# A hybrid decoder step: the sample queries as the stationary operand against the initial states

## The chip, the cores and the metric

The kernel runs on one core of a Trainium2 chip. The metric is the device time of one execution in microseconds (us). Times of an instruction and the granted clock of TensorE come from one profiled execution of the kernel, taken by the hardware profiler; a median over three unprofiled runs stands beside it. "2.4 GHz" and "1.2 GHz" are the two levels of TensorE's clock; the profile gives the granted clock as a share of the upper one.

## The reference, cut to what matters

One decoder layer has two branches with a common input projection and a common output projection: a gated linear recurrence (HGRN2, 8 heads, keys and values of 128) and a sliding-window attention. It is computed for a prompt (1 sequence of 1024 tokens) and for a sample (8 sequences, "batches", of 4 new tokens each, so 32 tokens). The change lies in the recurrence of the sample. For each head, with the initial state S of each batch (128 x 128) as an input:

```python
def hgrn2_chunk(S, q, k, v, logf):
    b = jnp.cumsum(logf, axis=1)
    ...
    att = jnp.einsum('bthk,bshk,btshk->bhts', q, k, decay)
    o = jnp.einsum('bhts,bshv->bthv', att, v) + jnp.einsum('bthk,bhkv->bthv', q * jnp.exp(b), S)
    b_last = b[:, -1]
    k_dec = k * jnp.exp(b_last[:, None] - b)
    S_new = jnp.exp(b_last)[..., None] * S + jnp.einsum('bshk,bshv->bhkv', k_dec, v)
    return S_new, o
```

The second term of `o` is what the change computes in another way: for each of the 8 batches, 4 decayed queries (q times exp(b), called `qI` in the kernel) times that batch's own 128 x 128 initial state (`s0` in the kernel). The state itself is then decayed and updated (`S_new`), which is an output. All data is float32.

## The kernel before

The kernel is one program of five instruction streams (TensorE, VectorE, ScalarE, GpSimd, and the DMA issues on SyncE) with semaphores written by hand. The class `Steps` numbers the steps of each engine in an order written out as lists of names (`products`, `squares_of_head`, `head_products` and so on); an engine waits for a step of another by its number, and each engine runs its own stream in order.

The normalised input (1056 tokens: 1024 of the prompt, 32 of the sample) is held in SBUF as a rounded part and a rest, and every projection block of 128 columns is computed in three slots of 352 tokens; a slot is 24 matmuls of 352 columns (`slot`, line 968), with the weights split likewise into `w_h` (ScalarE, line 630) and `w_l` (GpSimd, `split_lo`, line 558). The first slot of a block waits for both.

The heads of the recurrence are a loop of 8 rounds (the first and the last written out). In a head, TensorE interleaves the slots of the next head's blocks f, q, z and of its own block i with the recurrence: turning values and keys (line 1029), the products inside chunks (lines 1060 to 1076), the products `u` of keys and values for the state (line 1080), two slots of block q, then the outputs: `o0` and `o1` of the prompt (lines 1090 and 1092), and `os` of the sample (lines 1095 and 1098), a third slot of block q, the update `us` of the sample's states (line 1103), the first slot of block z, and then the mean of squares `ms` (lines 1109 and 1110), which waits for VectorE's step `so1`.

In `os`, one matmul writes the part inside the batch (line 1095), and then, for each batch, the state `s0[:, m, :]` is the stationary operand and 4 query columns move (line 1098). The profile counts two passes, each with its own weight load, for a float32 matmul, so line 1098 makes 16 passes in a head.

Beside TensorE, three streams matter for the change:

- GpSimd, in `head`: `split_lo` of two blocks, the products `v3`, `v_exp`, `split_lo(B(2))`; then it waits for TensorE's `os` and decays the states in place (`s0e`, line 581), and then follow `split_lo(B(3))`, which the first slot of block z needs, and, as the first step of the next round, `split_lo(B(0))` of the next head.
- VectorE, in `head`: the products, the copies of turned keys (`kt0`, `kt1`, `kts`), the chain of states (`s1` to `s8`, lines 1502 and 1509, which starts when `u0` is done), the masked products (`att0`, `att1`, `atts`), the exponents of the next head (lines 1419 to 1453), the first gated slot of q (`q0`, line 1402), the gated outputs (line 1521), the rests of the squares (line 1531), `q1`, the addition of `us` to the states (`so0`, `so1`, line 1537), and the further gates.
- ScalarE: exponentials, copies out of PSUM, sigmoids, the splits `w_h`, and the squares of the outputs (`squares`, lines 740 and 741), which wait for `o0`, `o1` and `os`.

After the heads follow the projections of the two branches, the attention and the output, which the change does not touch.

Of the kernel before, what the change touches and what calls it, by code (L numbers as in the profile page):

```python
# [32 lines left out]
ALU = mybir.AluOpType  # L33
ACT = mybir.ActivationFunctionType

P = 128
D = 1024
KT = D // P
SEQ = 1024
NB, DEC = 8, 4  # L40
# [51 lines left out]
def hybrid_step(nc, x_prompt, x_sample, state_hgrn, cache_k, cache_v, norm_in, w_in, lb_logits, a_gnorm,  # L92
# [23 lines left out]
    turned = ["vt0", "vt1", "vts", "v3_hi", "v3_hi2"]  # L116
    squares_of_head = ["sq0", "sh0", "sq1", "sh1", "sqs", "shs"]
    act = Steps([
# [16 lines left out]
    exponents = ["kf", "scan", "kDa", "kDs", "a64q", "a64k", "a32q", "a32k", "cs", "css", "xa", "xas", "xc"]  # L135
    products = ["kD", "m64q", "m64k", "m32q", "m32k", "dqm", "dkm", "qIm", "kt0", "kt1", "kts", "k3_hi", "k3_hi2", "k3_lo"]
    chain = [f"s{c}" for c in range(1, NC + 1)]
# [3 lines left out]
    dve = Steps([  # L141
        ("pro", ["par", "lbm", "lbd0", "lbd1", "lbs", "lbr", "lb", "oml", "noml", "mean"] + per_tile(["xn"], ["lo_a", "lo_b"])
         + ["att0", "atts0", "reset", "reset_p", "reset_s"]
         + exponents[:2] + ["q0"] + exponents[2:4] + ["q1"] + exponents[4:8] + ["q2"] + exponents[8:] + each_slot("z"), 1, 0),
# [14 lines left out]
    head_products = ["vt0", "vt1", "vts", "kt0", "kt1", "kts", "p0", "p1", "ps", "u0", "u1",  # L159
                     "o0", "o1", "os", "us0", "us1", "ms0", "ms1", "mss"]  # L160
    pe = Steps([
# [17 lines left out]
    with ctx:  # L179
        def sb(name, shape, dt=F32, where=ctx):  # L180
            return where.enter_context(nc.sbuf_tensor(name, shape, dt))
# [17 lines left out]
        ident = sb("ident", [P, P])  # L199
        mean_m = sb("mean_m", [P, P], F32R)  # L200
        par = sb("par", [P, 32])
        lb = sb("lb", [P, HEADS])
# [48 lines left out]
        k3 = sb("k3", [3 * NS, P], F32R, where=area)  # L251
        v3 = sb("v3", [3 * NS, P], F32R, where=area)
        area.close()

# [113 lines left out]
        span = lambda g: slice(g * W, (g + 1) * W)  # L368
        chunks = lambda a: a.rearrange("p (c t) -> p c t", c=NC)
        part = {"0": slice(0, 512), "1": slice(512, SEQ), "s": slice(SEQ, T)}  # L370
        half = lambda g: slice(g * 512, (g + 1) * 512)
# [181 lines left out]
        def _(g):  # L553
# [11 lines left out]
            def head(i):  # L565
# [13 lines left out]

                g.wait_ge(pe_done, pe.at(now, "os"))  # L580
                g.tensor_tensor(s0[:], s0[:], E[:, NC:NC + NB].rearrange("p (b o) -> p b o", o=1).to_broadcast([P, NB, P]),  # L581
# [38 lines left out]
        def _(a):  # L620
# [65 lines left out]
            def head(i):  # L686
# [49 lines left out]
                def squares():  # L736

                    for n, src in (("0", ps_e[:]), ("1", ps_c[:]), ("s", ps_d[:, 0:NS])):
                        a.wait_ge(pe_done, pe.at(now, f"o{n}"))
                        a.activation(vT[:, part[n]], src, ACT.Square).then_inc(act_done, act.tick(now, f"sq{n}"))  # L740
                        a.activation(sq_h[:, part[n]], src, ACT.Square).then_inc(act_done, act.tick(now, f"sh{n}"))
# [214 lines left out]
        def _(t):  # L956
# [63 lines left out]
            def head(i):  # L1020
# [64 lines left out]
                t.wait_ge(dve_done, dve.at(now, "atts"))  # L1085
                t.wait_ge(dve_done, dve.at(now, "qIm"))
                for n, bank in enumerate((ps_e, ps_c)):
# [5 lines left out]
                    mm.then_inc(pe_done, pe.tick(now, f"o{n}"))  # L1093
                t.wait_ge(s0_loaded, i * 16 + 16)
                nc.tensor.matmul(ps_d[:, 0:NS], v_tok[0:NS, NC, :], att_s[:, :], start=True, stop=True)
                for m in range(NB):
                    e = SEQ + DEC * m
                    mm = nc.tensor.matmul(ps_d[:, DEC * m:DEC * (m + 1)], s0[:, m, :], qI[:, e:e + DEC], start=False, stop=True, skip_group_check=True)  # L1098
                mm.then_inc(pe_done, pe.tick(now, "os"))
                gate_slot(2, "sf", (act_done, act), 2)  # L1100
# [251 lines left out]
        def _(v):  # L1352
# [18 lines left out]

            v.tensor_scalar(mean_m[:], ident[:], 0.0, 1.0 / P, ALU.mult, ALU.add).then_inc(dve_done, dve.tick(pr, "mean"))
            v.wait_ge(g_loaded, 16)
            for t in range(NC + 2):
# [16 lines left out]
            v.memset(att[:], 0.0).then_inc(dve_done, dve.tick(pr, "att0"))  # L1391
            v.memset(att_s[:], 0.0).then_inc(dve_done, dve.tick(pr, "atts0"))

            v.memset(reset[:], 1.0).then_inc(dve_done, dve.tick(pr, "reset"))
# [64 lines left out]
            def head(i):  # L1459
# [4 lines left out]
                def need(steps, sem_, name):  # L1464
                    v.wait_ge(sem_, steps.at(now, name))

                def done(name):
                    return dve.tick(now, name)
# [17 lines left out]
                for n, bank in enumerate((ps_c, ps_d)):  # L1486
                    need(pe, pe_done, f"kt{n}")
                    v.tensor_copy(k_tok[:, 4 * n:4 * n + 4, :], bank[:].rearrange("p (c v) -> p c v", c=4)).then_inc(dve_done, done(f"kt{n}"))
                need(pe, pe_done, "kts")
                v.tensor_copy(k_tok[0:NS, NC, :], ps_e[0:NS, P:2 * P]).then_inc(dve_done, done("kts"))  # L1490
# [281 lines left out]
```

## Time and profile before

| | us |
|---|---|
| median of 3 runs (1328.01 to 1328.28) | 1328.07 |
| the profiled execution, its own time | 1327.93 |
| its span from the first to the last instruction | 1326.1 |
| TensorE busy in the span (97%) | 1290.7 |
| VectorE busy (45%) | 593.1 |
| ScalarE busy (39%) | 516.7 |
| GpSimd busy (20%) | 260.7 |

The mean granted clock of TensorE is 0.986 of full speed. The busy time of an engine is summed over the whole span, in which stages follow each other that have different limits; a busy TensorE may also be at its lower clock or in passes that move few columns. So the rows shown further down are taken from one head, the second of eight, and compared with other heads where these differ.

### The profile page before, as it was taken

The numbers are of one execution on the slowest core, as the hardware profiler recorded it, in microseconds if no ns is written. First come the engines' busy times: TensorE is split into PE (matmuls) and PEld (weight loads), VectorE is DVE, ScalarE is ACT, GpSimd is POOL, SyncE is SP. The second block draws the span as 40 slices with busy tenths as digits, with TensorE's granted clock in tenths as the row PEclk, the third lists the DMA queues.
The fourth block names the chain that finished last, engine by engine and source line by source line (L and its number), as shares of the span: only waits on it lengthen the run. The fifth ranks groups of instructions, "written<-read, shape, count | busy, mean of one in ns | idle before, by whom it ended". The sixth has DMA issues, their size and how long they took to land.

```text
span 1326.1 us, 23484 instructions
## 1 busy us (share of the span) xinstructions
PE 1290.7 (97%) x9148; PEld 1224.2 (92%) x9148; DVE 593.1 (45%) x1237; ACT 516.7 (39%) x1019; POOL 260.7 (20%) x119
## 2 busy tenths in 40 slices
PE   4999999999999999999999999999999999999998
PEld 4999999999999999999999989889888899999885
DVE  6646657474746465600000155555555202345122
ACT  6453635445353535611111354555454324114111
POOL 0222221221322222212222201111110111342000
PEclk9999999999999999999999999999999899999999
DMA  6212121302021221111112211111100312241331
GB/s 197 66 33 66 35 64 34 79 18 79 24 73 47 66 65 35 46 50 47 47 47 52 69 33 32 32 32 32 32 16 1 106 32 64 56 104 32 114 127 38
DMA packets 136750, 73.61 MB, mean 56 GB/s; under 512 B 37185, under 2 KB 133138, under 8 KB 136690
## 3 DMA queue, kind: packets, MB, share of 16 engines
q1 hardware_dynamic: 136706, 72.99, 20.0%
q8 instruction: 31, 0.51, 0.2%
q14 instruction: 13, 0.11, 0.0%
HBM read 63.77 MB, written 10.22 MB: 56 GB/s over the span
## 4 chain that ended last, share of the span: by engine, by line
PE 54%; DVE 4%; issue 1%; ACT 0%; DVEq 0%; ACTq 0%
PE pj L968 36%; PE pj L984 3%; PE pj L1331 3%; DVE scores L1620 2%; PE ps_e L1208 1%; PE ps_a L1331 1%; PE ps_e L1331 1%; PE ps_d L1208 1%; PE ps_a L1169 1%; PE ps_c L1331 1%; PE ps_d L1331 1%; PE ps_b L1331 1%; DVE scores L1610 1%; PE ps_c L1196 1%; PE ps_a L1196 1%; PE ps_b L1196 1%
## 5 line engine op out<-in xcount | busy, mean ns | idle before, releaser
L968 PE MATMUL pj<-xn_h,w_h 128*128 128x352 f32 x1704 | 564.6, 331 | 4.5 <-DVE xn_l L1387 1.9
L968 PE MATMUL pj<-xn_h,w_l 128*128 128x352 f32 x1704 | 553.5, 325 | 0.0
L968 PE MATMUL pj<-xn_l,w_h 128*128 128x352 f32 x1704 | 553.0, 325 | 0.0
L558 POOL TENSOR_TENSOR w_l<-w_raw,w_h 128x1024 fp32r<-128x1024 f32 x82 | 203.2, 2477 | 695.9 <-ACT w_h L630 695.9
L968 PEld LDWEIGHTS pj<-xn_h,w_h 128*128 128x128 f32 x1704 | 325.3, 191 | 13.3 <-issue 3.4
L968 PEld LDWEIGHTS pj<-xn_l,w_h 128*128 128x128 f32 x1704 | 325.6, 191 | 0.2
L968 PEld LDWEIGHTS pj<-xn_h,w_l 128*128 128x128 f32 x1704 | 325.3, 191 | 0.0
L630 ACT ACTIVATE w_h<-w_raw 128x1024 fp32r<-128x1024 f32 x82 | 86.4, 1054 | 114.4 <-PE pj L968 100.1
L1568 DVE TENSOR_TENSOR mg<-sg,pj 128x352 f32 (+1 forms) x24 | 12.4, 521 | 151.9 <-PE pj L968 150.4
L835 ACT ACTIVATE scores<-scores,stat 128x256 f32<-128x256 f32 (+1 forms) x128 | 61.4, 480 | 0.0
L968 PE MATMUL pj<-hl_l,w_h 128*128 128x352 f32 x168 | 54.2, 323 | 0.0
L968 PE MATMUL pj<-hl_h,w_l 128*128 128x352 f32 x168 | 54.2, 323 | 0.0
L968 PE MATMUL pj<-hl_h,w_h 128*128 128x352 f32 x168 | 54.0, 321 | 0.0
L1402 DVE TENSOR_TENSOR zs<-zs,pj 128x352 f32<-128x352 f32 x24 | 12.5, 521 | 78.2 <-ACT zs L661 78.2
L581 POOL TENSOR_TENSOR s<-s,E 128x1024 f32<-128x1024 f32 x8 | 15.2, 1899 | 158.0 <-PE ps_d L1098 158.0
L661 ACT ACTIVATE zs<-pj 128x352 f32<-128x352 f32 x24 | 11.2, 465 | 86.3 <-PE pj L968 86.3
L949 ACT ACTIVATE y_sq<-y_o 128x1024 f32<-128x1024 f32 (+1 forms) x9 | 9.5, 1060 | 79.6 <-DVE y_o L1711 79.6
L1407 DVE TENSOR_TENSOR xn_l<-hb,xn_h 128x1056 fp32r<-128x1056 f32 x8 | 10.3, 1303 | 64.1 <-ACT xn_h L669 64.1
L661 ACT ACTIVATE sg<-pj 128x352 f32<-128x352 f32 x24 | 10.9, 465 | 66.7 <-PE pj L968 66.7
L1610 DVE TENSOR_SCALAR scores<-scores,stat 128x256 f32<-128x256 f32 (+1 forms) x128 | 35.5, 341 | 1.1
L661 ACT ACTIVATE zb<-pj 128x352 f32<-128x352 f32 x24 | 10.4, 463 | 63.3 <-DVE hb L1647 38.3
L1531 DVE TENSOR_TENSOR sq_l<-vT,sq_h 128x512 fp32r<-128x512 f32 (+1 forms) x24 | 33.6, 1451 | 0.0
(362 smaller groups left out, 2006.9 us busy)
## 6 DMA issues: line engine op xcount, KB each, us to landing
w_raw<-in_w_in_dram SPq DMA_DIRECT2D x132, 256.0 KB, 3.4
x_t<-in_x_prompt_dram SPq DMA_DIRECT2D x8, 512.0 KB, 9.4
s<-in_state_hgrn_dram SPq DMA_DIRECT2D x8, 512.0 KB, 4.2
out_dram<-s SPq DMA_DIRECT2D x8, 512.0 KB, 3.2
w_raw<-in_w_pa_dram SPq DMA_DIRECT2D x16, 256.0 KB, 3.0
w_raw<-in_w_pb_dram SPq DMA_DIRECT2D x16, 256.0 KB, 4.4
wo_raw<-in_w_out_dram SPq DMA_DIRECT2D x8, 512.0 KB, 3.8
x_o<-in_x_prompt_dram SPq DMA_DIRECT2D x8, 512.0 KB, 4.2
```

The source lines that it names most:

```text
L558: g.tensor_tensor(w_l[p][:], w_raw[p][:], w_h[p][:].bitcast(F32), ALU.subtract).then_inc(w_lo_ready, 1)
L630: a.activation(w_h[p][:], w_raw[p][:], ACT.Copy).then_inc(w_hi_ready, 1)
L661: a.activation(out[:, span(g)], pj[g][:, 0:W], ACT.Sigmoid).then_inc(act_done, act.tick(where, f"{name}{g}"))
L835: a.activation(scores[:, u, keys], scores[:, u, keys], ACT.Exp, bias=stat[:, 1, u:u + 1], accum_out=stat[:, 3, u:u + 1]).then_inc(act_done ...
L968: mm = nc.tensor.matmul(pj[g][:, 0:W], w[:, kt, :], x[:, kt, span(g)], start=(kt == 0 and m == 0), stop=(kt == KT - 1 and m == 2))
L984: mm = nc.tensor.matmul(pj[g][:, 0:W], w[:, kt, :], x[:, kt, span(g)], start=(kt == 0 and m == 0), stop=(kt == KT - 1 and m == 2))
L1196: mm = nc.tensor.transpose(bank[:, o:o + P], scores[:, 2 * n + h, w * P:(w + 1) * P], ident[:, :])
L1208: mm = nc.tensor.matmul(bank[rows_h, o:o + P], v_tk[:, n - 1 + w, rows_h], PT[:, n % 3, 2 * h + w, :], start=(w == 0 or n == 0), stop=(w = ...
L1331: mm = nc.tensor.matmul(bank_of(n, m)[0:r, :], x[:, kt, cols], wo_rhs(m, lo, kt), start=(kt == 0 and i == 0), stop=(kt == KT - 1 and i == 2))
L1531: tt(sq_l[:, part[n]], vT[:, part[n]], sq_h[:, part[n]].bitcast(F32), ALU.subtract).then_inc(dve_done, done(f"sl{n}"))
L1610: v.tensor_scalar(target[:, u, keys(u)], target[:, u, keys(u)], st[:, 4, u:u + 1], None, ALU.mult).then_inc(dve_done, dve.tick(now, f"n{u}"))
L1620: v.tensor_tensor_reduce(out=scores[:, u, lo:2 * P], in0=bank[:, o + lo:o + 2 * P], in1=bias[:, h, lo:2 * P], scale=1.0, scalar=-3e38, op0 ...
```

## The change

For each head VectorE copies the sample's decayed queries into a new tile `qIx` (128 x 8 x 32): slice m is zero but for the four columns of batch m. It is zeroed once in the prologue. The copy stands between `kt1` and `kts`. On TensorE, a new step `osr` ahead of `o0` takes slice m of `qIx` as the stationary operand (32 columns) and moves the state `s0[:, m, :]` (128 columns); batches 0 to 3 go to four groups of 32 rows of PSUM, and batches 4 to 7 are added to them. ScalarE copies the 128 x 128 result to SBUF (`os_sb`), ahead of its first square. After `o1`, a matmul with `os_sb` as the stationary operand and `ident4`, four 32 x 32 unit matrices on top of each other, as the moving one adds the four groups and turns them, on top of the part of line 1095. GpSimd's `s0e` waits for `osr` in place of `os`. The wait for the loaded states moves with `osr`. Three small additions in VectorE's prologue build `ident4`.

```diff
--- before.py
+++ after.py
@@ -114,7 +114,7 @@
     norms = ["rl0", "rl1", "rls", "rx"]
     exponentials = ["v0", "ebl", "ebs", "xkD", "v1", "x64", "x32", "v2", "xdq", "xdk", "xqI"]
     turned = ["vt0", "vt1", "vts", "v3_hi", "v3_hi2"]
-    squares_of_head = ["sq0", "sh0", "sq1", "sh1", "sqs", "shs"]
+    squares_of_head = ["osr", "sq0", "sh0", "sq1", "sh1", "sqs", "shs"]
     act = Steps([
         ("pro", ["lb0", "lb1"] + per_tile(["ss", "ln", "rstd"], ["hi_a", "hi_b"]) + each_slot("sf") + ["lnf"]
          + each_slot("sigq") + each_slot("sigz"), 1, 0),
@@ -133,14 +133,14 @@
         ("out", [f"{s}{t}" for t in range(NC + 1) for s in ("ss", "ln", "rs")], 1, 0),
     ])
     exponents = ["kf", "scan", "kDa", "kDs", "a64q", "a64k", "a32q", "a32k", "cs", "css", "xa", "xas", "xc"]
-    products = ["kD", "m64q", "m64k", "m32q", "m32k", "dqm", "dkm", "qIm", "kt0", "kt1", "kts", "k3_hi", "k3_hi2", "k3_lo"]
+    products = ["kD", "m64q", "m64k", "m32q", "m32k", "dqm", "dkm", "qIm", "kt0", "kt1", "qIx", "kts", "k3_hi", "k3_hi2", "k3_lo"]
     chain = [f"s{c}" for c in range(1, NC + 1)]
     masked = ["att0", "att1", "atts"]
     gated_head = ["gate0", "gate1", "gates", "sl0", "sl1", "sls"]
     merged = [f"{s}{n}" for n in range(2 * SLOTS) for s in "gm"]
     dve = Steps([
-        ("pro", ["par", "lbm", "lbd0", "lbd1", "lbs", "lbr", "lb", "oml", "noml", "mean"] + per_tile(["xn"], ["lo_a", "lo_b"])
-         + ["att0", "atts0", "reset", "reset_p", "reset_s"]
+        ("pro", ["par", "lbm", "lbd0", "lbd1", "lbs", "lbr", "lb", "oml", "noml", "mean", "i4a", "i4b", "i4c"] + per_tile(["xn"], ["lo_a", "lo_b"])
+         + ["att0", "atts0", "qIx0", "reset", "reset_p", "reset_s"]
          + exponents[:2] + ["q0"] + exponents[2:4] + ["q1"] + exponents[4:8] + ["q2"] + exponents[8:] + each_slot("z"), 1, 0),
         ("head", ["ha"] + products + chain + masked + exponents + ["q0"] + gated_head
          + ["q1", "so0", "so1", "q2"] + each_slot("z"), HEADS - 1, 1),
@@ -157,7 +157,7 @@
         ("out", [f"{s}{t}" for t in range(NC + 1) for s in ("ya", "yb", "yn")], 1, 0),
     ])
     head_products = ["vt0", "vt1", "vts", "kt0", "kt1", "kts", "p0", "p1", "ps", "u0", "u1",
-                     "o0", "o1", "os", "us0", "us1", "ms0", "ms1", "mss"]
+                     "osr", "o0", "o1", "os", "us0", "us1", "ms0", "ms1", "mss"]
     pe = Steps([
         ("pro", ["par"] + [f"{s}{t}" for t in range(NC + 1) for s in ("xa", "xb")], 1, 0),
         ("head", head_products, HEADS - 1, 0),
@@ -198,6 +198,7 @@
         kT = sb("kT", [P, T])
         ident = sb("ident", [P, P])
         mean_m = sb("mean_m", [P, P], F32R)
+        ident4 = sb("ident4", [P, NS])
         par = sb("par", [P, 32])
         lb = sb("lb", [P, HEADS])
         oml = sb("oml", [P, HEADS])
@@ -250,6 +251,9 @@
 
         k3 = sb("k3", [3 * NS, P], F32R, where=area)
         v3 = sb("v3", [3 * NS, P], F32R, where=area)
+
+        qIx = sb("qIx", [P, NB, NS], where=area)
+        os_sb = sb("os_sb", [P, P], where=area)
         area.close()
 
 
@@ -367,6 +371,7 @@
         sp_out = st_prompt[0, 0].rearrange("h k v -> k h v")
         span = lambda g: slice(g * W, (g + 1) * W)
         chunks = lambda a: a.rearrange("p (c t) -> p c t", c=NC)
+        own_batch = lambda a: a.rearrange("p m (b t) -> p (m b) t", t=DEC)[:, 0:NB * NB:NB + 1, :]
         part = {"0": slice(0, 512), "1": slice(512, SEQ), "s": slice(SEQ, T)}
         half = lambda g: slice(g * 512, (g + 1) * 512)
         by_head = lambda a, k: a.rearrange("p (k n h) -> p k h n", h=2, n=QU // 2)[:, k, :, :]
@@ -577,7 +582,7 @@
                                 ALU.mult).then_inc(pool_done, pool.tick(now, "vexp"))
                 split_lo(B(2))
 
-                g.wait_ge(pe_done, pe.at(now, "os"))
+                g.wait_ge(pe_done, pe.at(now, "osr"))
                 g.tensor_tensor(s0[:], s0[:], E[:, NC:NC + NB].rearrange("p (b o) -> p b o", o=1).to_broadcast([P, NB, P]),
                                 ALU.mult).then_inc(pool_done, pool.tick(now, "s0e"))
                 split_lo(B(3))
@@ -735,6 +740,8 @@
 
                 def squares():
 
+                    a.wait_ge(pe_done, pe.at(now, "osr"))
+                    a.activation(os_sb[:], ps_d[:, P:2 * P], ACT.Copy).then_inc(act_done, act.tick(now, "osr"))
                     for n, src in (("0", ps_e[:]), ("1", ps_c[:]), ("s", ps_d[:, 0:NS])):
                         a.wait_ge(pe_done, pe.at(now, f"o{n}"))
                         a.activation(vT[:, part[n]], src, ACT.Square).then_inc(act_done, act.tick(now, f"sq{n}"))
@@ -1083,7 +1090,12 @@
                 gate_slot(2, "sf", (act_done, act), 1)
 
                 t.wait_ge(dve_done, dve.at(now, "atts"))
-                t.wait_ge(dve_done, dve.at(now, "qIm"))
+                t.wait_ge(dve_done, dve.at(now, "qIx"))
+                t.wait_ge(s0_loaded, i * 16 + 16)
+                for m in range(NB):
+                    j = m % 4
+                    mm = nc.tensor.matmul(ps_d[NS * j:NS * (j + 1), P:2 * P], qIx[:, m, :], s0[:, m, :], start=(m < 4), stop=(m >= 4))
+                mm.then_inc(pe_done, pe.tick(now, "osr"))
                 for n, bank in enumerate((ps_e, ps_c)):
                     for j in range(4):
                         c = 4 * n + j
@@ -1091,12 +1103,9 @@
                         if c:
                             mm = nc.tensor.matmul(bank[:, j * P:(j + 1) * P], S[:, c - 1, :], qI[:, c * P:(c + 1) * P], start=False, stop=True)
                     mm.then_inc(pe_done, pe.tick(now, f"o{n}"))
-                t.wait_ge(s0_loaded, i * 16 + 16)
-                nc.tensor.matmul(ps_d[:, 0:NS], v_tok[0:NS, NC, :], att_s[:, :], start=True, stop=True)
-                for m in range(NB):
-                    e = SEQ + DEC * m
-                    mm = nc.tensor.matmul(ps_d[:, DEC * m:DEC * (m + 1)], s0[:, m, :], qI[:, e:e + DEC], start=False, stop=True, skip_group_check=True)
-                mm.then_inc(pe_done, pe.tick(now, "os"))
+                t.wait_ge(act_done, act.at(now, "osr"))
+                nc.tensor.matmul(ps_d[:, 0:NS], v_tok[0:NS, NC, :], att_s[:, :], start=True, stop=False)
+                nc.tensor.matmul(ps_d[:, 0:NS], os_sb[:, :], ident4[:, :], start=False, stop=True).then_inc(pe_done, pe.tick(now, "os"))
                 gate_slot(2, "sf", (act_done, act), 2)
                 t.wait_ge(pool_done, pool.at(now, "vexp"))
                 for n, bank in enumerate((ps_a, ps_b)):
@@ -1370,6 +1379,10 @@
             v.tensor_scalar(noml[:], lb[:], 1.0, -1.0, ALU.mult, ALU.add).then_inc(dve_done, dve.tick(pr, "noml"))
 
             v.tensor_scalar(mean_m[:], ident[:], 0.0, 1.0 / P, ALU.mult, ALU.add).then_inc(dve_done, dve.tick(pr, "mean"))
+            tt(ident4[:], ident[:, 0:NS], ident[:, NS:2 * NS], ALU.add).then_inc(dve_done, dve.tick(pr, "i4a"))
+            for j, step in ((2, "i4b"), (3, "i4c")):
+                v.wait_ge(dve_done, dve.at(pr, "i4a" if j == 2 else "i4b"))
+                tt(ident4[:], ident4[:], ident[:, NS * j:NS * (j + 1)], ALU.add).then_inc(dve_done, dve.tick(pr, step))
             v.wait_ge(g_loaded, 16)
             for t in range(NC + 2):
                 if t <= NC:
@@ -1390,6 +1403,7 @@
             v.wait_ge(pe_done, pe.at(pr, f"xb{NC}"))
             v.memset(att[:], 0.0).then_inc(dve_done, dve.tick(pr, "att0"))
             v.memset(att_s[:], 0.0).then_inc(dve_done, dve.tick(pr, "atts0"))
+            v.memset(qIx[:], 0.0).then_inc(dve_done, dve.tick(pr, "qIx0"))
 
             v.memset(reset[:], 1.0).then_inc(dve_done, dve.tick(pr, "reset"))
             v.wait_ge(dve_done, dve.at(pr, "reset"))
@@ -1486,6 +1500,8 @@
                 for n, bank in enumerate((ps_c, ps_d)):
                     need(pe, pe_done, f"kt{n}")
                     v.tensor_copy(k_tok[:, 4 * n:4 * n + 4, :], bank[:].rearrange("p (c v) -> p c v", c=4)).then_inc(dve_done, done(f"kt{n}"))
+                need(dve, dve_done, "qIm")
+                v.tensor_copy(own_batch(qIx[:]), qI[:, SEQ:T].rearrange("p (b t) -> p b t", b=NB)).then_inc(dve_done, done("qIx"))
                 need(pe, pe_done, "kts")
                 v.tensor_copy(k_tok[0:NS, NC, :], ps_e[0:NS, P:2 * P]).then_inc(dve_done, done("kts"))
                 need(dve, dve_done, "kts")
```

## Rows read from the trace of the kernel before

**Rows 1.** Timeline, TensorE, second head: start us, us, line, out<-in, count, [idle before].
```profile
166.69 0.61 PE L1090 MATMUL ps_e<-att,v_tok 128*128 128x128 f32 x4
...
169.81 0.39 PE L1092 MATMUL ps_c<-qI,S 128*128 128x128 f32 x2
170.13 0.40 PE L1095 MATMUL ps_d<-att_s,v_tok 32*128 32x32 f32 x2
170.46 1.95 PE L1098 MATMUL ps_d<-qI,s 128*128 128x4 f32 x16
172.27 0.41 PE L968 MATMUL pj<-xn_h,w_h 128*128 128x352 f32 x1
...
177.33 0.40 PE L968 MATMUL pj<-xn_h,w_h 128*128 128x352 f32 x1 [0.53 <-POOL w_l L558]
```

**Rows 2.** Windows of TensorE in heads 2, 3, 8: us, busy (matmuls), granted clock, DMA.
```profile
172.27:175.68 3.41, 3.41 (x23) 1.00 0.00 0
233.14:236.55 3.41, 3.41 (x13) 0.50 0.00 0
...
540.34:543.75 3.41, 3.41 (x13) 0.50 0.00 0
```

**Rows 3.** Timeline, TensorE, first matmul of `ms` in heads 1, 2, 7, 8.
```profile
120.57 0.40 PE L1109 MATMUL ps_a<-sq_h,mean_m 128*128 128x512 f32 x1
181.27 0.40 PE L1109 MATMUL ps_a<-sq_h,mean_m 128*128 128x512 f32 x1
...
488.49 0.39 PE L1109 MATMUL ps_a<-sq_h,mean_m 128*128 128x512 f32 x1
547.39 0.50 PE L1109 MATMUL ps_a<-sq_h,mean_m 128*128 128x512 f32 x1 [1.21 <-DVE s L1537]
```

**Rows 4.** Windows of TensorE: lines 1065, 1069; lines 1263, 1264 (groups of 32 rows).
```profile
151.83:152.86 1.03, 1.03 (x98) 1.00 0.00 0
1038.93:1040.04 1.11, 1.10 (x64) 1.00 1.18 284
```

**Rows 5.** Timeline, GpSimd, second head.
```profile
172.49 1.90 POOL L581 TENSOR_TENSOR s<-s,E 128x1024 f32<-128x1024 f32 x1 [19.79 <-PE ps_d L1098]
...
177.86 2.40 POOL L558 TENSOR_TENSOR w_l<-w_raw,w_h 128x1024 fp32r<-128x1024 f32 x1 [0.67 <-ACT w_h L630]
```

**Rows 6.** Timeline, VectorE, second head.
```profile
149.50 3.28 DVE L1492 CAST k<-k_tok 32x128 fp32r<-32x128 f32 x1
...
158.36 0.29 DVE L1502 COPY S<-ps_c 128x128 f32<-128x128 f32 x1 [5.02 <-PE ps_c L1080]
...
165.89 1.23 DVE L1430 TENSOR_TENSOR kD<-b 128x1024 f32<-128x1024 f32 x1
...
167.13 0.69 DVE L1439 TENSOR_TENSOR d<-b 128x512 f32<-128x512 f32 x1
...
171.85 0.51 DVE L1402 TENSOR_TENSOR q<-q,pj 128x352 f32<-128x352 f32 x1
...
173.76 4.08 DVE L1531 TENSOR_TENSOR sq_l<-vT,sq_h 128x512 fp32r<-128x512 f32 x3
...
178.79 0.67 DVE L1537 TENSOR_TENSOR s<-s,ps_b 128x512 f32<-128x512 f32 x1
```

**Rows 7.** Timeline, GpSimd and VectorE, in the prologue.
```profile
51.70 2.87 POOL L558 TENSOR_TENSOR w_l<-w_raw,w_h 128x1024 fp32r<-128x1024 f32 x1 [9.55 <-ACT w_h L630]
...
52.71 2.95 DVE L1430 TENSOR_TENSOR kD<-b 128x1024 f32<-128x1024 f32 x1
```

**Rows 8.** Timeline, ScalarE, second head: a square, a weight split.
```profile
168.45 0.60 ACT L740 ACTIVATE vT<-ps_e 128x512 f32<-128x512 f32 x1 [4.92 <-PE ps_e L1092]
...
176.73 1.05 ACT L630 ACTIVATE w_h<-w_raw 128x1024 fp32r<-128x1024 f32 x1
```

**Rows 9.** Waits: who waited for whom, us in total, times, longest.
```profile
DVE k L1419 <- ACT b L675: 6.5, 1, 6.5
...
DVE x_n L1380 <- DMA g_row<-in_norm_in_dram: 2.5, 1, 2.5
```

## The prediction

> **What bounds the kernel now.** The first view is the page's busy time, in the table above: TensorE is busy for 97% of the span, and no other engine for half of it. So the time is that of TensorE's stream, and what matters is how fast its passes follow each other, where it waits, and which clock it has. The second view is the timeline of one head [rows 1]. From the last pair of passes of line 1092 (169.81, two passes of 0.113 us, so free at 170.04) to the first matmul of the next slot (172.27) the sample's outputs take 2.23 us. The 16 passes of line 1098 follow each other by (172.27 - 170.46) / 16 = 0.113 us although each moves only four columns; the passes of 128 columns around them have the same spacing. The same rows show a wait: the first slot of block z comes at 177.33 after 0.53 us of waiting for GpSimd's weights.
>
> The third view is the granted clock by windows [rows 2]. In the second head the slot behind the four-column passes has 23 matmuls in 3.41 us at 2.4 GHz. In the third head only 13 fit into the same time: the clock is at 1.2 GHz, and it fell right behind the four-column passes. The rows show the first and the last of six such heads, the third to the eighth; in the first two it did not fall. A fall costs 10 matmuls of (181.27 - 177.33) / 24 = 0.164 us, so 1.6 us. The first matmul of `ms` marks the heads [rows 3]: 60.70 us from the first to the second, and (488.49 - 181.27) / 5 = 61.44 us for each of the next five. A fall thus makes a head 0.74 us longer and not 1.6, since it swallows the wait for GpSimd and VectorE's finished work is simply met later.
>
> **What the change takes from TensorE.** The new `osr` has 16 passes of 128 columns on 32 stationary columns. If the four groups did not overlap, they would take 16 x 0.113 = 1.81 us; if they overlap fully, a quarter, 0.45 us. The nearest rows are forms with groups of 32 rows [rows 4]: 98 passes, nearly all of 32 columns, in 1.03 us, and 64 passes, half of 128 and half of 32 columns, in 1.11 us, where 32 wide ones in a row alone would take 3.6 us. So the groups run side by side. With all of the 1.11 us laid on the wide ones, 16 take 0.56 us, which I use. To this I add two changes of form at 0.09 us (170.04 to 170.13 in [rows 1]): 0.74 us. At the old place line 1095 stays (170.04 to 170.46, 0.42 us) with two turning passes (0.23 us). Sum 1.39 us against 2.23 us: TensorE is 0.84 us ahead per head. Without four-column passes I expect no fall of the clock there. If TensorE alone set the end, this would be a clear gain.
>
> **What it sets off.** GpSimd waited 19.79 us for `os` and started `s0e` at 172.49; `split_lo(B(3))` follows, and the next head's at 177.86, which took 2.40 us [rows 5]. Now `s0e` is released by `osr`, at about 166.69 + 0.74 + 0.2 = 167.6. What VectorE does then is in [rows 6]: from the chain of states at 158.36 (released by TensorE) to the end of `so1` at 179.46 its instructions follow without a gap, 21.1 us. At 167.13 it is in line 1439, and up to `q0` (171.85) it runs lines 1439 to 1453, all on SBUF alone.
>
> The price of such a meeting is in [rows 7]: line 1430 took 2.95 us beside a `split_lo`, and 1.23 us alone [rows 6]. Of 1.86 us side by side it lost 1.72, or 92%: VectorE's instruction stands still while GpSimd's runs. Line 1531 shows it in the head itself [rows 6]: three instructions took 4.08 us; two of the same 128 x 512 form cost 0.69 us each alone (line 1439) and the small one fits beside them, so 1.38 us. Before, the head thus lost 2.70 us. The Trainium skill says why not all lines suffer: "GPSIMD Engine Reference", Specifications, has GpSimd's SBUF interfaces shared with VectorE, with contention for VectorE instructions in a two-port mode or with two SBUF inputs. By that rule all of lines 1439 to 1453 stand still, and the sum below holds; the rows show it for 1430 and 1531, and no row shows 1439 beside GpSimd. The rule speaks against this change.
>
> After the change, `s0e` (1.90 us) and `split_lo` (2.40 us) fall wholly into lines 1439 to 1453: 4.30 x 0.92, about 3.9 us. Then `q0` ends at 172.36 + 3.9 = 176.26. TensorE reaches the first slot of block z at 177.33 - 0.53 - 0.84 = 175.96 (GpSimd's weights are long there), waits for `q0`, and is ready for `ms` 3.94 us later, at 180.2.
>
> Line 1531 now begins at 173.76 + 3.9 = 177.66. ScalarE's split of the next block comes 0.84 us earlier than 176.73 and takes 1.05 us [rows 8], so GpSimd's third instruction runs from 177.02 to 179.42 and holds line 1531 for 1.76 x 0.92 = 1.6 us; before, it ran beside `q1` and `so0`, which read PSUM. So `so1` ends at 179.46 - 2.70 + 3.9 + 1.6 = 182.26, and `ms` starts at 182.3 instead of 181.27. Bounds of the 5.5 us held: nothing, or all of 4.30 + 2.40 = 6.7 us. Behind `ms` TensorE finds q1 and q2 ready and goes on as before.
>
> What costs nothing: the copy into `qIx` stands before the chain of states, where VectorE idles 5.02 us [rows 6]; even held as long as line 1492 (3.28 us) it fits, and without that cover it would cost up to 3.3 us. ScalarE's copy into `os_sb` falls into its 4.92 us of idle before the first square [rows 8]; uncovered, about 0.6 us. The additions for `ident4` stand where VectorE waits 2.5 us for a load, the zeroing of `qIx` ahead of a wait of 6.5 us for ScalarE [rows 9]. The wait for loaded states moves 3.4 us ahead of a load that is a head old. SP issues the store of the states after `so1`, 2.8 us later than before (182.26 against 179.46); the next loads of weights wait in SP's queue behind it, and are needed about 9 us later.
>
> **The sum**, against the profiled execution (1327.93 us; the median is 0.14 above). Without a fall every head takes 60.70 + 1.0 = 61.7 us. First `ms`: 1.0 later. Six heads to the seventh `ms`: 6 x 61.7 = 370.2 against 488.49 - 120.57 = 367.9, so 2.3 later. Last head: it has no exponents, `so1` waits there for TensorE's `us`, and TensorE gains 0.84 and a fall of 1.6, so 2.4 earlier. Together 0.9 us later.
>
> There remains the clock. TensorE now stands idle from 180.2 to 182.3, 2.1 us, nearly as long as the 2.23 us that brought falls before. So falls may come at `ms`, each 1.6 us that nothing swallows. In how many heads, no row says: before, six in a row, where all had the same length; one fall now makes the next head meet the clock at another point. I take one. 1327.93 + 0.9 + 1.6 = 1330.4, and 0.14 for the median: 1330.6 us, 0.2% above before. The measurement can tell about 0.2%, or 2.7 us, from no change, so this lies at its edge. The size of the hold may be off by 0.25 us a head, 1.8 us in seven: its own range is 1328.8 to 1332.4.
>
> **Rivals.** (a) VectorE is not held, or finds time elsewhere: then TensorE sets the end, `ms` comes at 175.96 + 3.94 = 179.9, 1.4 earlier, heads take 59.3 us; the seventh `ms` is 1.4 + 367.9 - 355.8 = 13.5 earlier, and the last head 2.4 more: 1312. It decides as soon as the holds stay under 3.1 us a head instead of 5.5. For it speaks that line 1439 is never seen held, against it [rows 7]. Chance 0.10. (b) Only the third hold is missing: `ms` at 180.7, heads 60.1 us: 1318. Chance 0.07. Both end on the faster side. (c) The groups don't overlap: TensorE is 0.41 us behind, GpSimd's third instruction starts at 178.27 and holds line 1531's second part for 2.2 us, `ms` at 182.9, heads 62.3 us: 7.5 later at the seventh `ms`, 1.2 back in the last head: 1334.4. [rows 4] speak against it. Chance 0.08. (d) The number of falls: none 1329.0 (chance 0.18), one 1330.6 (0.32), two or three 1332.2 to 1333.8 (0.22), more 0.03.
>
> **The numbers.** Faster by over 0.2% are (a) and (b), 0.17. Within 0.2% (up to 1330.7) lie no fall and half of one fall, and some of the rest by the spread of the hold: 0.40. Slower 0.43. The range 1323 to 1336 leaves out (a), (b) and many falls, 0.2.
>
> **What would show it.** Right: four-column passes gone and 2.4 GHz behind `o1` in all heads; `s0e` near 167.6; line 1439 or 1440 at some 2.5 to 3 us; TensorE waiting for line 1402 and, by about 2 us, for line 1537 ahead of line 1109. Wrong: lines 1439 to 1453 at their old lengths beside GpSimd, `ms` released by TensorE, or `osr` over 1 us.

## The result and the profile after

The changed kernel takes 1333.1 us (median of 19 runs, 1328.92 to 1336.11) where the kernel before takes 1328.66 (19 runs, 1325.71 to 1330.2): a ratio of the means of 1.0028, interval 1.0021 to 1.0036. It is slower by 0.28%, a small difference, but its interval leaves out no change. The profiled execution took 1334.27 us with a span of 1332.5. TensorE is busy for less time than before (1281.8 us against 1290.7) and the kernel is longer, so more was lost in waiting than was saved in work. The line numbers of the kernel after are higher by 5 to 16: a slot is line 975, os became lines 1107 and 1108, `ms` is line 1118, VectorE's lines 1439 and 1440 are 1453 and 1454, 1531 is 1547, 1537 is 1553.

The page of the kernel after: busy time by engine, and the chain of work that ended last by engine and by line.

```profile
PE 1281.8 (96%) x9164; PEld 1208.3 (91%) x9164; DVE 611.9 (46%) x1249; ACT 517.9 (39%) x1027; POOL 260.7 (20%) x119
...
PE 81%; DVE 13%; issue 3%; ACT 2%; DMA 1%; DVEq 0%; SPq 0%; ACTq 0%
PE pj L975 59%; PE pj L991 3%; PE pj L1340 2%; DVE sq_l L1547 2%; DVE scores L1636 2%; DVE d L1453 2%; DVE d L1454 1%; PE ps_e L1217 1%; PE ps_a L1340 1%; PE ps_e L1340 1%; PE ps_d L1217 1%; PE ps_a L1178 1%; DVE S L1525 1%; DVE b L1437 1%; PE ps_c L1340 1%
```

The chain runs through VectorE's lines 1453, 1454 and 1547. Those three are the ones to look at. First TensorE, second head, the timeline that answers to [rows 1]:

```profile
167.34 0.32 PE L975 MATMUL pj<-xn_h,w_l 128*128 128x352 f32 x1
167.59 0.64 PE L1097 MATMUL ps_d<-s,qIx 128*32 128x128 f32 x16
168.16 0.71 PE L1102 MATMUL ps_e<-att,v_tok 128*128 128x128 f32 x4
...
171.39 0.39 PE L1104 MATMUL ps_c<-qI,S 128*128 128x128 f32 x2
...
172.04 0.41 PE L1108 MATMUL ps_d<-ident,os_sb 128*128 128x32 f32 x2
172.28 0.41 PE L975 MATMUL pj<-xn_h,w_h 128*128 128x352 f32 x1
...
177.29 0.40 PE L975 MATMUL pj<-xn_h,w_h 128*128 128x352 f32 x1 [0.46 <-DVE q L1416]
```

`osr` holds TensorE for 168.16 - 167.59 = 0.57 us, and the old place now takes 172.28 - 171.62 = 0.66 us (the last pair of line 1104 is free at 171.39 + 2 x 0.113). So TensorE's part came as promised. But ahead of block z it waits for VectorE's `q0`, no longer for GpSimd's weights. The timeline of GpSimd and VectorE in the same head, against [rows 5, 6]:

```profile
168.34 2.03 POOL L586 TENSOR_TENSOR s<-s,E 128x1024 f32<-128x1024 f32 x1 [14.80 <-PE ps_d L1097]
170.34 2.81 POOL L563 TENSOR_TENSOR w_l<-w_raw,w_h 128x1024 fp32r<-128x1024 f32 x1
177.89 2.41 POOL L563 TENSOR_TENSOR w_l<-w_raw,w_h 128x1024 fp32r<-128x1024 f32 x1 [4.74 <-ACT w_h L635]
...
167.93 0.69 DVE L1453 TENSOR_TENSOR d<-b 128x512 f32<-128x512 f32 x1
168.54 2.38 DVE L1454 TENSOR_TENSOR d<-b 128x512 f32<-128x512 f32 x1
170.84 2.86 DVE L1453 TENSOR_TENSOR d<-b 128x512 f32<-128x512 f32 x1
173.63 0.68 DVE L1454 TENSOR_TENSOR d<-b 128x512 f32<-128x512 f32 x1
...
178.45 3.10 DVE L1547 TENSOR_TENSOR sq_l<-vT,sq_h 128x512 fp32r<-128x512 f32 x3
...
182.50 0.67 DVE L1553 TENSOR_TENSOR s<-s,ps_b 128x512 f32<-128x512 f32 x1
```

Of four instructions of one form, the first and the last take 0.69 and 0.68 us; the two that lie under `s0e` and `split_lo` take 2.38 and 2.86. Line 1547 lies under GpSimd's third instruction. What TensorE sees of it, the first matmul of `ms` in heads 1 to 4, 7 and 8, against [rows 3]:

```profile
119.84 0.50 PE L1118 MATMUL ps_a<-sq_h,mean_m 128*128 128x512 f32 x1 [2.15 <-DVE s L1553]
183.23 0.50 PE L1118 MATMUL ps_a<-sq_h,mean_m 128*128 128x512 f32 x1 [1.84 <-DVE s L1553]
245.19 0.50 PE L1118 MATMUL ps_a<-sq_h,mean_m 128*128 128x512 f32 x1 [1.88 <-DVE s L1553]
308.56 0.50 PE L1118 MATMUL ps_a<-sq_h,mean_m 128*128 128x512 f32 x1 [1.89 <-DVE s L1553]
...
494.27 0.50 PE L1118 MATMUL ps_a<-sq_h,mean_m 128*128 128x512 f32 x1 [1.88 <-DVE s L1553]
552.49 0.50 PE L1118 MATMUL ps_a<-sq_h,mean_m 128*128 128x512 f32 x1 [1.22 <-DVE s L1553]
```

A wait of 1.8 to 2.2 us stands in each of the first seven heads, where before there was none; the last head waits 1.22 us, as it did before (1.21). Two lengths of head show: 245.19 - 183.23 = 61.96 us, and 183.23 - 119.84 = 63.39 or 308.56 - 245.19 = 63.37. The granted clock tells them apart, in windows of TensorE (us, busy and matmuls, clock, DMA) as in [rows 2]:

```profile
120.41:123.82 3.41, 3.41 (x13) 0.50 0.48 154
172.28:175.69 3.41, 3.41 (x23) 1.00 0.00 0
...
246.70:250.11 3.41, 3.41 (x14) 0.50 0.38 113
495.88:499.29 3.41, 3.41 (x13) 0.50 0.47 120
```

Behind os the clock is now at 2.4 GHz, with 23 matmuls in the window. It falls to 1.2 GHz behind the wait at `ms`, in three of the seven heads that wait there for about 2 us, and such a fall makes a head 63.38 - 61.96 = 1.42 us longer. The clock of the other runs fits this: the seven with a mean granted clock of 0.995 took 1328.92 to 1330.95 us, the seven with 0.990 or 0.991 took 1333.68 to 1336.11. Apart from the profiled one they were not traced, so how many falls at `ms` each had is not shown.

### The profile page after: what moved, and what is told of

It reads as the page before. It is cut to its first block, busy times and chain, and to the rows that moved or that the text cites. A ratio compares the mean times of both kernels' runs of the same rounds, so it can differ in the third digit from the quotient of the medians.

```text
span 1332.5 us, 23554 instructions
## 1 busy us (share of the span) xinstructions
PE 1281.8 (96%) x9164; PEld 1208.3 (91%) x9164; DVE 611.9 (46%) x1249; ACT 517.9 (39%) x1027; POOL 260.7 (20%) x119
## 4 chain that ended last, share of the span: by engine, by line
PE 81%; DVE 13%; issue 3%; ACT 2%; DMA 1%; DVEq 0%; SPq 0%; ACTq 0%
PE pj L975 59%; PE pj L991 3%; PE pj L1340 2%; DVE sq_l L1547 2%; DVE scores L1636 2%; DVE d L1453 2%; DVE d L1454 1%; PE ps_e L1217 1%; PE ps_a L1340 1%; PE ps_e L1340 1%; PE ps_d L1217 1%; PE ps_a L1178 1%; DVE S L1525 1%; DVE b L1437 1%; PE ps_c L1340 1%
## 5 line engine op out<-in xcount | busy, mean ns | idle before, releaser
L1421 DVE TENSOR_TENSOR xn_l<-hb,xn_h 128x1056 fp32r<-128x1056 f32 x8 | 10.4, 1304 | 64.6 <-ACT xn_h L674 64.5
L666 ACT ACTIVATE zb<-pj 128x352 f32<-128x352 f32 x24 | 10.4, 463 | 63.4 <-DVE hb L1663 38.4
L1705 DVE TENSOR_TENSOR sgb<-sgb,pj 128x352 f32 (+1 forms) x24 | 12.5, 520 | 46.6 <-PE pj L975 37.9
```

The costliest lines, as they stand in the source:

```text
L666: a.activation(out[:, span(g)], pj[g][:, 0:W], ACT.Sigmoid).then_inc(act_done, act.tick(where, f"{name}{g}"))
```

## The experiments

All are compared with the kernel before on the same chip. Their line numbers differ from those of the kernel they start from by up to four.

**late_release.** The changed kernel with GpSimd's old release: `s0e` waits for the end of the sample's outputs again.

```diff
-                g.wait_ge(pe_done, pe.at(now, "osr"))
+                g.wait_ge(pe_done, pe.at(now, "os"))
```

> The changed kernel, but GpSimd's s0e waits for os (the turning pass) again and not for osr; all of TensorE's change stays. Theory H (GpSimd's s0e and split_lo stand in VectorE's way): s0e comes behind VectorE's lines on SBUF alone, lines 1453 and 1454 take 0.69 us each again, GpSimd's weights are there 0.9 us earlier than before the change, TensorE waits for them about 0.5 us at block z and not at all for line 1553 at ms. Heads of 60.70 - 0.9 = 59.8 us and no fall of the clock at os or ms: about 1316 us. Rival (VectorE is late for another reason: the added copies, or ScalarE's copy, and GpSimd's place does not matter): 1331 to 1333 us, as the changed kernel.

1317.23 us (1316.73 to 1320.17), ratio 0.9924 (0.991 to 0.9937). One wait decides between slower and faster, and the new passes and copies, which all stay, can't be what made the changed kernel slower. VectorE and GpSimd in its second head and TensorE's `ms` in the third, timeline:

```profile
165.00 0.68 DVE L1453 TENSOR_TENSOR d<-b 128x512 f32<-128x512 f32 x1
...
170.42 3.54 DVE L1547 TENSOR_TENSOR sq_l<-vT,sq_h 128x512 fp32r<-128x512 f32 x3
...
168.39 1.96 POOL L586 TENSOR_TENSOR s<-s,E 128x1024 f32<-128x1024 f32 x1 [18.99 <-PE ps_d L1108]
170.32 2.39 POOL L563 TENSOR_TENSOR w_l<-w_raw,w_h 128x1024 fp32r<-128x1024 f32 x1
...
237.38 0.50 PE L1118 MATMUL ps_a<-sq_h,mean_m 128*128 128x512 f32 x1 [0.97 <-DVE s L1553]
```

Line 1453 is free again. The expectation missed one thing: GpSimd still holds line 1547, as it held line 1531 before the change (3.54 us here, 4.08 there), in heads 3, 5 and 6 for so long (5.8 us) that TensorE waits at `ms` for about 1 us, and heads take 59.5 or 60.6 us instead of 59.8. In the last head the wait is 2.31 us.

**third_late.** The changed kernel, with only the third meeting taken away: GpSimd's third instruction waits until VectorE has the rests of the squares (line 1547) behind it.

```diff
                 split_lo(B(3))
                 if is_last(i):
                     split_lo(B(4))
+                else:
+                    g.wait_ge(dve_done, dve.at(now, "sls"))
```

> The changed kernel, but GpSimd's split_lo for the next head's first block waits until VectorE has its three sq_l instructions behind it (step sls); s0e stays released by osr. Theory H, the third hold: line 1547 takes 0.69 us instead of 2.40, ms comes about 1.6 us earlier, TensorE stands idle ahead of it for some 0.3 us instead of 1.9, heads of about 60.3 us, and no or few falls of the clock at ms: 1318 to 1322 us. Lines 1453 and 1454 stay at 2.4 to 2.9 us and TensorE goes on waiting 0.5 us for line 1416 at block z. Rival (the moved split_lo now holds q1, so0 and so1, which read PSUM, as long): 1331 to 1333 us.

1317.02 us (1316.71 to 1318.81), ratio 0.9924 (0.9911 to 0.9938). The timeline of its second head: VectorE, GpSimd, and TensorE's `ms`.

```profile
168.36 2.85 DVE L1455 TENSOR_TENSOR d<-b 128x512 f32<-128x512 f32 x1
...
175.96 1.39 DVE L1549 TENSOR_TENSOR sq_l<-vT,sq_h 128x512 fp32r<-128x512 f32 x3
...
177.75 2.40 POOL L563 TENSOR_TENSOR w_l<-w_raw,w_h 128x1024 fp32r<-128x1024 f32 x1 [7.09 <-DVE sq_l L1549]
...
179.03 0.50 PE L1120 MATMUL ps_a<-sq_h,mean_m 128*128 128x512 f32 x1 [0.17 <-DVE s L1555]
```

1317.0 lies 1 us under the range expected. The first hold is there in full (2.39 and 2.85 us), the one on the squares (here line 1549) is gone, and the wait at `ms` shrinks from 1.84 to 0.17 us. So the first hold alone costs TensorE hardly anything at `ms`, and 0.45 us at block z; it is the hold on the squares on top of it that makes TensorE wait at `ms`. `split_lo` beside `so0` and `so1` (line 1555, which reads PSUM) left these at 0.68 us.

**early_pass.** The kernel before, whose four-column passes and line 1095 move ahead of `o0`, and with them the release of `s0e`. No new pass, no copy.

```diff
                 t.wait_ge(dve_done, dve.at(now, "qIm"))
+                t.wait_ge(s0_loaded, i * 16 + 16)
+                nc.tensor.matmul(ps_d[:, 0:NS], v_tok[0:NS, NC, :], att_s[:, :], start=True, stop=True)
+                for m in range(NB):
+                    e = SEQ + DEC * m
+                    mm = nc.tensor.matmul(ps_d[:, DEC * m:DEC * (m + 1)], s0[:, m, :], qI[:, e:e + DEC], start=False, stop=True, skip_group_check=True)
+                mm.then_inc(pe_done, pe.tick(now, "os"))
                 for n, bank in enumerate((ps_e, ps_c)):
...
                     mm.then_inc(pe_done, pe.tick(now, f"o{n}"))
-                t.wait_ge(s0_loaded, i * 16 + 16)
...
-                mm.then_inc(pe_done, pe.tick(now, "os"))
```

> The kernel before, with its 16 four-column passes and line 1095 moved ahead of o0, and nothing else: TensorE's work is the same, only os, and with it s0e, comes earlier. Theory H: s0e starts about 3.4 us earlier, inside lines 1439 and 1440; these two instructions stretch by about 3.9 us in sum, line 1531 is held by the next split_lo, TensorE waits for line 1537 ahead of ms, heads of about 62 us: 1333 to 1338 us, slower than before without any of the new passes. Rival (what costs time in the changed kernel lies in the new passes and copies): 1327 to 1330 us, as before.

1329.95 us (1328.66 to 1339.1), ratio 1.0027 (1.0008 to 1.0045): slower, but by less than expected; the median lies in the range of the rival. Its second head, timeline, and TensorE's window behind the moved passes:

```profile
169.38 2.23 POOL L581 TENSOR_TENSOR s<-s,E 128x1024 f32<-128x1024 f32 x1 [16.41 <-PE ps_d L1091]
171.58 2.34 POOL L558 TENSOR_TENSOR w_l<-w_raw,w_h 128x1024 fp32r<-128x1024 f32 x1
179.74 2.40 POOL L558 TENSOR_TENSOR w_l<-w_raw,w_h 128x1024 fp32r<-128x1024 f32 x1 [5.82 <-ACT w_h L630]
...
169.78 1.91 DVE L1445 TENSOR_TENSOR cs<-b 128x32 f32<-128x32 f32 x1
171.61 2.35 DVE L1446 TENSOR_TENSOR cs<-b 128x8 f32<-128x8 f32 x1
...
177.89 1.39 DVE L1531 TENSOR_TENSOR sq_l<-vT,sq_h 128x512 fp32r<-128x512 f32 x3
...
169.87:173.28 3.41, 3.41 (x18) 0.50 0.00 0
```

The hold has the size expected, on other victims: lines 1445 and 1446 take 0.20 and 0.16 us alone (so their counterparts in the kernel after) and 1.91 and 2.35 here, 3.90 us lost. Even eight columns a partition wait for GpSimd's instruction to end. But the expectation that line 1531 is held too was wrong: the clock fell right behind the moved passes in all eight heads (169.87 in this one), ScalarE's split came later for it (178.61, against 176.73 in [rows 8]), and GpSimd's third instruction began at 179.74, when line 1531 was done. With one hold, `so1` was in time: TensorE waits at `ms` in none of the first seven heads. So this kernel's time does not tell the two theories apart; the rows show the hold without the new passes, and late_release sets the rival aside. Two of its eleven runs took 1338.8 and 1339.1 us at a higher clock (0.992 and 0.991, the others 0.985 to 0.987). A third instruction that came in time to meet line 1531 where the clock did not fall would give that, but neither run was traced.

**copy_only.** The kernel before with the copy into `qIx`, which nothing reads.

```diff
+                need(dve, dve_done, "qIm")
+                v.tensor_copy(own_batch(qIx[:]), qI[:, SEQ:T].rearrange("p (b t) -> p b t", b=NB)).then_inc(dve_done, done("qIx"))
                 need(pe, pe_done, "kts")
```

> The kernel before with VectorE's copy into qIx added at the same place as in the changed kernel (and the zeroing of qIx), which nothing reads; the passes of TensorE and the release of s0e are those of before. The copy falls into VectorE's idle 5 us ahead of the chain of states. If it is hidden: 1327.5 to 1329.5 us, the same as before within 0.1%. If it is not: up to 3.3 us a head, as much as 1350 us. Also here the copy should take over 3 us beside GpSimd's split_lo, as in the changed kernel, and line 1508's cast little.

1328.23 us (1326.86 to 1329.94), ratio 1.0003 (0.9994 to 1.0012). The timeline of GpSimd and VectorE ahead of the chain of states:

```profile
149.72 2.36 POOL L560 TENSOR_TENSOR w_l<-w_raw,w_h 128x1024 fp32r<-128x1024 f32 x1
...
148.57 3.54 DVE L1493 COPY qIx<-qI 128x32 f32<-128x32 f32 x1
...
152.34 0.21 DVE L1497 CAST k<-k_tok 32x128 fp32r<-32x128 f32 x1
...
157.74 0.29 DVE L1507 COPY S<-ps_c 128x128 f32<-128x128 f32 x1 [4.63 <-PE ps_c L1082]
```

The copy of 32 columns takes 3.54 us and ends, at 152.11, with GpSimd's `split_lo` (152.08). It leaves 4.63 us of idleness: it is hidden, and only takes over the hold that the cast of [rows 6] (3.28 us) had.

**swapped.** The changed kernel with GpSimd's two instructions put where VectorE reads PSUM, and ScalarE's split of the weights moved up so that it is ready for them.

```diff
+                split_lo(B(3))
+                if not is_last(i):
+                    g.wait_ge(dve_done, dve.at(now, "xc"))
                 g.wait_ge(pe_done, pe.at(now, "osr"))
                 g.tensor_tensor(s0[:], s0[:], E[:, NC:NC + NB].rearrange("p (b o) -> p b o", o=1).to_broadcast([P, NB, P]),
                                 ALU.mult).then_inc(pool_done, pool.tick(now, "s0e"))
-                split_lo(B(3))
...
+                split_hi(B(3))
                 log_f(now, i + 1)
-                split_hi(B(3))
```

> The changed kernel, with GpSimd's split_lo(B(3)) ahead of s0e, s0e waiting also for the end of VectorE's lines on SBUF alone (step xc), and ScalarE's split_hi(B(3)) ahead of log_f so that the split is there in time. Theory H: split_lo(B(3)) now runs beside VectorE's chain of states and its copies by mask, which read PSUM, and s0e beside q0 and the gates, which read PSUM too; none of them is held, lines 1453, 1454 and 1547 take 0.69 us each, TensorE waits neither at block z nor at ms, heads of 61.95 - 2.05 - 0.62 = 59.3 us without a fall: 1309 to 1314 us, below late_release and third_late. Rival (instructions that read PSUM are held as well, or ScalarE's later log_f makes VectorE late): 1317 us or more.

1307.92 us (1307.32 to 1311.52), ratio 0.9853 (0.9836 to 0.987): faster than late_release and third_late, and 1 us under the range expected. Its second head, timeline:

```profile
154.54 2.40 POOL L563 TENSOR_TENSOR w_l<-w_raw,w_h 128x1024 fp32r<-128x1024 f32 x1 [5.85 <-ACT w_h L637]
168.05 1.90 POOL L589 TENSOR_TENSOR s<-s,E 128x1024 f32<-128x1024 f32 x1 [11.12 <-DVE dk L1469]
...
155.79 1.11 DVE L1527 SCALAR_TENSOR_TENSOR S<-S,E,ps_d 128x128 f32<-128x128 f32 x3
...
168.23 0.75 DVE L1539 SCALAR_TENSOR_TENSOR ha<-ps_e,par,zs 128x512 f32 x1
...
169.72 1.49 DVE L1549 TENSOR_TENSOR sq_l<-vT,sq_h 128x512 fp32r<-128x512 f32 x3
...
175.67 0.39 PE L1120 MATMUL ps_a<-sq_h,mean_m 128*128 128x512 f32 x1
```

The chain of states takes its 1.11 us, the gates 0.75, line 1549 1.49 (1.39 in third_late): nothing is held by more than 0.1 us, and up to the seventh head TensorE waits neither at block z nor at `ms`. Heads take 59.07 to 59.13 us; expected were 59.3.

**before_swapped.** The same reordering on the kernel before (with os in place of osr).

> The kernel before, with its four-column passes, and the same reordering of GpSimd and ScalarE as in swapped. TensorE then has no wait at block z in any head. Theory: the heads with a fall of the clock behind the four-column passes have no wait left to lose and stay at 61.4 us; where the falls stay in six to eight heads the time is 1326 to 1329 us, so the reordering alone gives nothing and the difference to swapped (about 15 us) is what the new passes are worth once GpSimd is out of VectorE's way. Rival (the gain of swapped is that of the reordering alone): 1312 to 1318 us.

1327.85 us (1327.34 to 1329.26), ratio 0.9998 (0.9989 to 1.0007). TensorE's window behind the four-column passes, second head:

```profile
171.54:174.95 3.41, 3.41 (x13) 0.50 0.00 0
```

The clock falls in all eight heads, in the first two as well, and heads take 61.4 us. The reordering alone gives nothing; on top of it the new passes are worth 1.5%.

**swapped_serial.** The kernel swapped, with the eight products of `osr` in one group; ScalarE's copy and the turning pass shrink to 32 rows with it (not shown).

```diff
-                    mm = nc.tensor.matmul(ps_d[NS * j:NS * (j + 1), P:2 * P], qIx[:, m, :], s0[:, m, :], start=(m < 4), stop=(m >= 4))
+                    mm = nc.tensor.matmul(ps_d[0:NS, P:2 * P], qIx[:, m, :], s0[:, m, :], start=(m == 0), stop=(m == NB - 1))
```

> The kernel swapped, with all eight products of osr summed in one group of 32 columns in place of four side by side (the turning pass then has 32 rows). If the four groups run at the same time, as the starts of the 16 passes in the changed kernel say, osr now takes 16 x 0.113 = 1.8 us instead of 0.57, 1.24 us more a head with TensorE the bound: about 10 us above swapped, 1320 to 1323 us. Rival (side by side gains nothing): within 2 us of swapped.

1321.46 us (1320.29 to 1323.76), ratio 0.9948 (0.9935 to 0.9962). TensorE's timeline, second head:

```profile
166.25 1.93 PE L1098 MATMUL ps_d<-s,qIx 128*32 128x128 f32 x16
168.12 0.71 PE L1103 MATMUL ps_e<-att,v_tok 128*128 128x128 f32 x4
```

In a row the 16 passes take 1.87 us, side by side 0.57. Of the 13.5 us between the two kernels, eight times 1.30 are 10.4; in the profiled executions the rest lies ahead of the first `osr` and behind the last `ms`, where the two programs do the same.

**fill.** The changed kernel, with TensorE at work (eight products that nobody reads) while it waits for `so1`.

```diff
+                t.wait_ge(act_done, act.at(now, "shs"))
+                t.wait_ge(dve_done, dve.at(now, "gates"))
+                for m in range(8):
+                    nc.tensor.matmul(ps_d[:, 2 * P:3 * P], ident[:, :], ident[:, :], start=True, stop=True)
                 t.wait_ge(dve_done, dve.at(now, "so1"))
```

> The changed kernel with eight products of the identity by itself (16 passes, 1.8 us) into an unused part of ps_d ahead of TensorE's wait for so1, so that TensorE works through nearly all of its 2 us of idleness before ms; nothing reads them. GpSimd's holds and the wait for line 1553 stay as they are. Theory F (the falls of the clock at ms come because TensorE stood idle there): no fall at ms in any head, heads all of 61.95 us, 1328 to 1330 us, and little spread between the runs. Rival (the falls have another cause): 1331 to 1335 us, as the changed kernel.

1328.33 us (1327.11 to 1330.55), ratio 1.0004 (0.9995 to 1.0013). TensorE's window from `ms` on, head 3:

```profile
244.44:247.85 3.41, 3.41 (x20) 1.00 0.48 154
```

The holds are the same, and `ms` comes as long behind `osr` as in the changed kernel (182.47 - 166.84 = 15.63 us in the second head against 183.23 - 167.59 = 15.64), but TensorE idles there for 0.1 us only, and the clock stays at 2.4 GHz here and in all other heads. So the falls at `ms` come with TensorE's idleness. From the first `ms` to the eighth the rows say 548.99 - 120.63 = 428.36 us against 432.65: 4.29 us less, three falls of 1.42 (4.26). The whole kernel is 0.24% shorter (1.0028 against 1.0004). Not all of that need be the falls at `ms`: in the profiled executions the stretch behind the last `ms` differs too, by 3.3 us: the clock was at 1.2 GHz from 1059.08 to 1065.90 us in the changed kernel's and at no such place in this one's.

## Why the prediction came out as it did

Forecast were 1330.6 us with most of the chance on slower (0.43) or the same (0.40); measured 1333.1, inside the range. The mechanism held at each step; three sizes were off: the number of falls, the length of a head and the first `ms`.

- *TensorE's saving.* Forecast 0.84 us a head: 0.74 for `osr` (measured 0.57, with 0.1 us of a gap ahead of it) and 0.65 for the old place (0.66). From one `ms` to the slot behind os of the next head it is 172.27 - 120.57 = 51.70 us in the kernel before and 226.51 - 175.67 = 50.84 in swapped, neither with a wait or a fall in between: 0.86 saved. Falls behind os: none forecast, none seen. That the four-column passes bring them is shown from both sides: early_pass moves the passes and the falls move along, and none of the six kernels without such passes has a fall there.
- *The first hold.* Forecast 3.9 us; measured 2.38 + 2.86 - 2 x 0.69 = 3.86 us in the changed kernel and 3.90 in early_pass. late_release shows that the release of `s0e` is the cause. That the size fits so well is partly luck: the forecast laid 92% on GpSimd's lengths alone (4.30 us), but beside VectorE the two took 2.03 + 2.81 = 4.84 us, of which 3.86 is 80%. The rule of the Trainium skill that the prediction weighed ("GPSIMD Engine Reference", Specifications) agrees in direction: lines 1453 and 1454, on SBUF with two inputs, took 2.86 and 2.38 us instead of 0.69.
- *The third instruction.* Forecast 1.6 us on line 1531; the three instructions under line 1547 take 3.26 us in sum against 1.55 alone, so 1.7. third_late shows its part.
- *TensorE's waits.* Forecast 0.3 us for `q0` and 2.1 for `so1`; the rows say 0.46 and 1.84 to 2.15.
- *The length of a head.* Forecast 61.7, measured 61.95: off by 0.25 us a head or 1.5 us over six. VectorE's stretch from the chain of states to the end of `so1` (159.16 to 183.17, 24.0 us, against 23.9 forecast) accounts for 0.1 of it. Another 0.1 lies right behind the wait: the second matmul of `ms` starts 183.57 - 183.23 = 0.34 us after the first, where it was 181.50 - 181.27 = 0.23 before.
- *The first `ms`.* Forecast 1.0 us later; in the rows it is 0.7 earlier. From the first head's outputs to `ms` it is 119.84 - 104.20 = 15.64 us against 120.57 - 106.03 = 14.54, so 1.1 longer, as forecast; but these outputs began 1.8 us earlier. Over the ten profiled executions, with and without the change, they begin between 103.6 and 106.0 us, so this is not the change's.
- *The last head.* Forecast 2.4 us shorter: 552.49 - 494.27 = 58.22 holds the fall of the seventh head; without its 1.42 it is 56.8, 2.1 shorter than 58.90.
- *The number of falls.* This is the term that was mis-sized most. That idleness ahead of `ms` would bring falls was right, and fill shows it. One was taken, at 1.6 us; the profiled execution has three, at 1.42 each, and over the runs the 0.24% of fill, some 3.2 us, would be two on average. That is the branch of rival (d) with two or three falls, 1332.2 to 1333.8 us, which had a chance of 0.22. With none the prediction said 1329.0; fill has 1.0004 x 1328.07 = 1328.6. In late_release the clock falls behind the wait of 2.31 us at `ms`, and behind none of the three of about 1 us. Why it falls in some heads after a wait of 1.9 us and not in others, no run here settles.

Of the rivals, (a) and (b) fell: VectorE is held, three times. But the arithmetic of (b) was borne out where an experiment made it true: the third hold missing was priced at 1318 us with heads of 60.1, and third_late took 1317.0 with heads of 60.1. The nearest to (a), nothing held, is swapped: 1307.9 us against 1312, with heads of 59.07 against 59.3. (c) fell with the 0.57 us.

The two profiled spans differ by 6.4 us. In the rows: the first `ms` 0.7 earlier, the seven heads up to the eighth `ms` 5.8 later (432.65 against 426.82), and 1.3 later behind it, in stages that the change does not touch. Without the three falls (4.3 us) the seven heads are 1.6 later, where the forecast had 2.3 - 2.4, about nothing. That the first `ms` and the stages behind the heads nearly cancel is luck.

## What to carry to other kernels

An edit that makes one engine finish a step earlier also starts whatever was waiting for that step: look up who it is, and what it will run beside. Here 0.86 us a head saved on TensorE was turned into a loss by a GpSimd multiply that came out of the shadow of PSUM-reading instructions; putting GpSimd's two instructions back into such shadows turned 0.28% slower into 1.5% faster. And a short wait on TensorE (here 1.8 to 2.2 us) may cost its own length and a fall of the clock on top: price both.

## What was not expected of the hardware

- The hold goes by instruction, not by size: a VectorE instruction on 128x8 elements, 0.16 us alone, took 2.35 us beside one GpSimd instruction of 2.34 us. GpSimd pays as well: `s0e` 2.03 us instead of 1.90 and `split_lo` 2.81 instead of 2.40 in the changed kernel.
- A copy with one input is held too: 32 columns from SBUF to SBUF in 3.54 us. Beside GpSimd, VectorE's instructions that read PSUM kept their lengths (1.11 us for three steps of the chain of states and 0.75 for a gate in swapped, 0.68 for `so0` and `so1` in third_late).
- Filling TensorE's wait with matmuls that nothing reads made the changed kernel faster, 1.0004 instead of 1.0028 of the time before.
